# RWKV doubling levels: the modulation sum goes behind the add in the half slot of the second product

## What was changed

In the 24 half slots `dx1` to `dx6` the `mod_add` stands after the stage's add, and in the half slots that also hold a WLO (half 1) after that too. Work, tiles and semaphores are as before.

```diff
                 for half in range(2):
-                    for _ in range(mods_at(n, half)):
+                    behind = rw_stage(n, half)[1].startswith("dx")
+                    for _ in range(0 if behind else mods_at(n, half)):
                         mod_add(*divmod(q, KT))
                         q += 1
                     ld = rw_stage(n, half)[1].startswith("ld")
@@
                     elif kind == "norm":
                         norm_d(a)
+                    for _ in range(mods_at(n, half) if behind else 0):
+                        mod_add(*divmod(q, KT))
+                        q += 1
                     if half == 1 and ld:
                         split_lo(n + AHEAD)
```

## What the kernel has to compute

```python
c_act = jax.nn.silu(c)
mod = c_act @ w_mod[l] + b_mod[l]            # w_mod: 2048 x 12288
sh1, sc1, gt1, sh2, sc2, gt2 = [m[:, None, :] for m in jnp.split(mod, 6, axis=-1)]
h = x * (1.0 + sc1) + sh1
proj = h @ w_in[l]
...
def step(state, inp):                         # RWKV-7, one token
    r_t, w_t, k_t, v_t, a_t, b_t = inp
    sa = jnp.einsum('bhvk,bhk->bhv', state, a_t)
    state = (state * w_t[:, :, None, :] + sa[..., None] * b_t[:, :, None, :]
             + v_t[..., None] * k_t[:, :, None, :])
    return state, jnp.einsum('bhvk,bhk->bhv', state, r_t)
```

## The kernel as it stood

| | |
|---|---|
| time, median of 3 runs (lowest, highest) | 1390.85 us (1386.14, 1393.17) |
| span of the profiled execution | 1387.6 us |
| TensorE matmul busy | 1310.5 us (94%) |
| VectorE busy | 983.9 us (71%) |
| ScalarE busy | 564.8 us (41%) |
| chain that ended last | TensorE 77%, VectorE 12%, DMA 7%, issue 2%, ScalarE 2% |
| `mod_add` (L899) on VectorE, one of 118 in its largest group | 1278 ns |
| WLO (L880) on VectorE, one of 180 | 1222 ns |
| four RWKV units in the trace | about 193 to 400 us |

### Profiler output for the unedited kernel

One profiled execution on the slowest core, in us unless ns is written; L12 is line 12 of the kernel. 1 busy time (PEld: TensorE's weight loads), 2 busy tenths in 40 slices (PEclk: granted clock), 3 DMA queues, 4 the chain that ended last, 5 costly groups with the idle time before them and its releaser, 6 DMA issues.

```text
span 1387.6 us, 20251 instructions
## 1 busy us (share of the span) xinstructions
PE 1310.5 (94%) x7449; PEld 1133.3 (82%) x7449; DVE 983.9 (71%) x1273; ACT 564.8 (41%) x789; POOL 120.5 (9%) x208
## 2 busy tenths in 40 slices
PE   1988989999998999998999999999999999999996
PEld 1877888989787677787888888888888888888885
DVE  5677588887879878567788898756666566645456
ACT  1000533342433435444645455544545454333332
POOL 4332111101101110000001000000000000000000
PEclk9898999999999999999999999999999999999999
DMA  9999876757567665753788887666666657765653
GB/s 354 385 384 385 295 251 212 245 171 240 173 207 266 218 215 183 263 192 93 224 264 288 292 274 246 184 192 189 183 190 181 196 171 252 256 194 192 192 196 107
DMA packets 143199, 318.96 MB, mean 230 GB/s; under 512 B 12223, under 2 KB 19745, under 8 KB 142241
## 3 DMA queue, kind: packets, MB, share of 16 engines
q1 hardware_dynamic: 114672, 213.23, 47.7%
q0 software_dynamic: 28464, 104.89, 22.0%
HBM read 315.98 MB, written 2.10 MB: 229 GB/s over the span
## 4 chain that ended last, share of the span: by engine, by line
PE 77%; DVE 12%; DMA 7%; issue 2%; ACT 2%; POOL 0%; DVEq 0%; POOLq 0%; ACTq 0%
PE M L1506 43%; PE G L1506 33%; DMA MODA<-in_w_mod_dram 6%; DVE ACC L899 4%; DVE WLO L880 2%; DMA MODR<-in_w_mod_dram 1%; ACT WHI L542 1%; PE M L1683 1%; DVE SC L1174 0%; PE M L1789 0%; DVE SM L1172 0%; DVE SM L1186 0%; PE M L1924 0%; DVE X L1283 0%; POOL MODR L476 0%
## 5 line engine op out<-in xcount | busy, mean ns | idle before, releaser
L880 DVE TENSOR_TENSOR WLO<-RAW,WHI 128x1024 fp32r<-128x1024 f32 x180 | 218.9, 1222 | 150.8 <-ACT WHI L542 149.6
L1506 PE MATMUL G<-HH,WHI 128*128 128x512 f32 (+2 forms) x1376 | 310.1, 346 | 0.4 <-ACT WHI L542 0.4
L884 DVE TENSOR_TENSOR WLO<-RAW,WHI 128x1024 fp32r<-128x1024 f32 x174 | 212.1, 1222 | 112.3 <-ACT WHI L548 112.2
L542 ACT ACTIVATE WHI<-RAW 128x1024 fp32r<-128x1024 f32 x180 | 189.5, 1059 | 197.7 <-PE M L1506 126.8
L1506 PEld LDWEIGHTS G<-HH,WHI 128*128 128x128 f32 (+1 forms) x1376 | 231.7, 190 | 27.2 <-issue 3.7
L548 ACT ACTIVATE WHI<-RAW 128x1024 fp32r<-128x1024 f32 x174 | 183.3, 1057 | 164.8 <-PE G L1506 94.0
L1506 PE MATMUL G<-HH,WLO 128*128 128x256 f32 (+1 forms) x1040 | 193.9, 283 | 0.0
L1506 PE MATMUL M<-HH,WHI 128*128 128x512 f32 x704 | 176.3, 392 | 0.0
L1506 PEld LDWEIGHTS G<-HH,WLO 128*128 128x128 f32 (+1 forms) x1040 | 160.1, 190 | 6.9
L899 DVE SCALAR_TENSOR_TENSOR ACC<-MODR,SM,ACC 128x1024 f32<-128x1024 f32 x118 | 150.7, 1278 | 14.0 <-DMA MODR<-in_w_mod_dram 11.8
L1506 PE MATMUL G<-WHI,HH 128*128 128x512 f32 x448 | 150.9, 402 | 0.0
(11 more groups left out here) (299 smaller groups left out, 1456.0 us busy)
## 6 DMA issues: line engine op xcount, KB each, us to landing
RAW<-in_w_up_dram SPq DMA_DIRECT2D x176, 512.0 KB, 4.5
MODR<-in_w_mod_dram POOLq DMA_DIRECT2D x160, 512.0 KB, 5.3
RAW<-in_w_in_dram SPq DMA_DIRECT2D x88, 512.0 KB, 5.6
RAW<-in_w_down_dram SPq DMA_DIRECT2D x88, 512.0 KB, 4.4
MODA<-in_w_mod_dram POOLq DMA_DIRECT2D x32, 512.0 KB, 13.7
RAW<-in_w_out_dram SPq DMA_DIRECT2D x32, 512.0 KB, 4.5
X<-in_x_dram SPq DMA_DIRECT2D x2, 1024.0 KB, 8.2
XR<-in_x_dram POOLq DMA_DIRECT2D x2, 1024.0 KB, 6.2
```

The source lines that it names most:

```text
L542: act.activation(split_weights(n)[0], RAW[:, s, :, :], ACT.Copy).then_inc(hi_done, 1)
L880: dve.tensor_tensor(low, RAW[:, s, :, :], high.bitcast(f32), ALU.subtract).then_inc(lo_done, 1)
L884: dve.tensor_tensor(WLO[:, s, :, :], RAW[:, s, :, :], WHI[:, s, :, :].bitcast(f32), ALU.subtract).then_inc(lo_done, 1)
L1506: return pe.matmul(out_, l, r, start=start, stop=stop, skip_group_check=True)
```

## Measured

The edit cost 0.78% of the run time.

The changed kernel took 1399.76 us (median of seven runs, 1395.2 to 1405.12) against 1389.56 us for the kernel before (seven runs beside it). The ratio is 1.0078, with a 95% interval of 1.0057 to 1.0099: about 10 us slower. In a second comparison, later, it took 1398.26 us against 1388.65 us, ratio 1.0067 (1.0051 to 1.0084).

A forecast was written before the change was run, and what follows sets the result against it. The prediction took TensorE to bound the doubling levels, with VectorE just keeping up. Costs of about 1 us and about 4 us, less 1.5 us of old waits, gave about 3.5 us more: 1394 us, range 1388 to 1400 us.

The forecast's parts named there:

- the sum of costs: Whole kernel: about 1 us at levels 3 and 4, about 4 us behind level 6, less 1.5 us of old waits.
- The add doesn't come earlier: Doubling levels: in most, the add waits for the high part (units 0, 2) or second product (units 1, 3), so it stays.
- The small wait for the add: TensorE's wait for the add, 1.9 us in total over four units, in three places; 1.5 us of old waits was subtracted.
- Two sums in a row at levels 3 and 4: VectorE, levels 3 and 4: two sums follow each other, some 0.3 us new waiting in each of four places, about 1 us.
- Two sums in a row ahead of the masks of gram2: Behind level 6: sums of dx6 and gram2 precede the masks; 0.7 to 1.2 us for each of four units, about 4 us.
- The strongest way to the other side: Old waits for the add go, later waits for ScalarE take up the latency behind gram2; time ends near 1389 us.

## Looking back

### Why the prediction was right on the direction and wrong on the size

The forecast was 1394 us, some 3.5 us slower; the kernel became about 10 us slower (1399.76 us against 1389.56, ratio 1.0078, interval 1.0057 to 1.0099). Slower by over 0.5% had been given a chance of 0.18, within 0.5% one of 0.75. That 1399.76 still lies inside the range, by 0.24 us, is luck: the loss is about three times the one that was forecast. The main cause of the loss is that in the sixth doubling level the moved sum and the next stage's own sum follow each other on VectorE, ahead of masks that TensorE is waiting for: with these four sums moved alone the kernel took 1395.77 us against 1388.88, ratio 1.0044, or 6.1 us. The second cause is a reduction on TensorE that needs a moved sum at once: with only the two such sums moved it took 1392.41 us against 1388.88, ratio 1.0028, or 3.9 us. The step that failed is the sum of costs: it had no term for those reductions, and its term for the sixth level was too small, because it held neither the full delay nor the lower clock behind a wait.

- **The add doesn't come earlier.** The prediction said that in most levels the add hangs on something other than the moved sum. This held. In units 0 and 2 VectorE now idles for the high part in the place of the sum (1.32 us in the first level looked at, 0.43 to 1.74 us in eight places), and the low part and the add follow as before; in units 1 and 3 the add still starts behind the second product. With only the other 18 sums moved, which collide with nothing, the kernel took 1387.33 us against 1388.28, ratio 0.9995 (0.9981 to 1.0009). The small wait for the add did go, as assumed: 1.0 us of TensorE's products (the 1.9 us of the prediction is the same wait counted at the weight loads).
- **Two sums in a row at levels 3 and 4 cost about 1 us.** Too much. The prediction counted four places, but there are eight (two levels in four units), and in only two of them does TensorE newly wait for the mask of a first product: its wait for these masks, XI, rose from 0.4 to 0.7 us.
- **Two sums in a row ahead of the masks of gram2, the stage behind the sixth level, cost about 4 us.** The mechanism was right, the size too small. With these four sums moved alone, the way from the last add to the first mask grew by 5.0 us over the four units, TensorE's wait for the masks by 4.6 us, and the time by 6.1 us. At least part of what lies between is the clock: behind one of these waits the granted clock was 0.79 for 8 us, and the stretch that follows took 8.41 us instead of 6.87. With gram2's own sum moved to a half slot where VectorE idles, the same four moved sums cost nothing (1388.87 us against 1388.65, ratio 1.0003).
- **What was missing: the reductions.** The prediction followed the sums' slots on VectorE and TensorE's waits for the add and the masks, but not the other reader of a sum, which it thereby put at nothing. When the sums of a part of the modulation vector are all made, TensorE reduces the part with sixteen narrow products, and in two of the 24 places it does so in the very next half slot. It waits 0.9 us there, and then mostly runs at 1.2 GHz for some microseconds: the two moved sums cost 3.9 us, of which the waits are 1.8. In the changed kernel with each reduction one half slot later, their wait and the lower clock behind them were gone (1395.43 us against 1388.28, ratio 1.0049).
- **What was missing: the clock.** No term of the sum had it. Over fourteen profiles the lower clock followed eight of ten reductions that had to wait, and none of eighteen that had not. It also goes with the spread of the changed kernel (1395.2 to 1405.12 us): the profiles of two executions, 1393.8 and 1401.1 us long, have the same waits and differ by five stretches that are 1.5 to 1.8 us longer, each with a lower clock. One of these stretches, behind the state of unit 0, has a lower clock in the kernel before too (0.79 from 236 to 244 us).
- **The strongest way to the other side**, a time near 1389 us because later waits for ScalarE would take up the delay behind gram2, did not come. TensorE's wait for ScalarE's result behind gram2 is 1.1 us before and after the change, so it took up nothing. A kernel with gram2's own sum behind its masks shows what such a delay does instead: the wait for the masks fell to 0.9 us, and the next wait for VectorE, for the state, rose from 2.8 to 5.2 us (1396.59 us against 1388.28).

Not settled is why the clock falls behind a given wait in one execution and not in the next, and why it fell behind waits of 0.9 us for a sum but never behind the waits of 0.95 and 1.46 us for the masks of gram2 in units 0 and 2.

### What to carry to other kernels

A filler operation has two costs to look up when it is moved within an in-order queue: what stands behind it now (above all the next stage's fillers, since two in a row can exceed what one does not), and everyone who reads its result, on every engine. If an engine has idle time somewhere in each round, move the filler there and not to the other side of a neighbour: three sums per unit (those of `turn`, `gram` and `gram2`) put into half slots where VectorE waited for TensorE took about 5 us off (1382.91 us against 1388.65, ratio 0.9963), while swapping the order in place cost about 10. Where TensorE runs nearly without a gap, a new wait can cost about twice its length: here 4.6 us more of waiting for masks and 1.8 us for the reductions' sums, with 1.0 us less for the add, became about 10 us.

### What the runs showed of the hardware that was not expected

Waits of 0.9 to 1.7 us on TensorE, in a stretch that is otherwise packed, were often followed by a granted clock of 0.57 to 0.79 over 4 to 8 us, that is, part of the time at 1.2 GHz and the rest at 2.4; in the five stretches that were compared this took 1.5 to 1.8 us more. It came in some executions of one kernel and not in others: behind the reduction of unit 1 it was 1.00 in one profile and 0.79 in another of the same kernel. Over all profiles it came behind eight of ten reductions that waited 0.9 us and behind seven of ten waits of 1.7 us for the masks of gram2, and in the same places without such a wait it never came. The Trainium skill, page "TensorE: Matmul & The Clock Gate", section "What's actually happening", says that the slow clock is the default and that activity releases it. This case's traces agree with it as far as they go: in those places the clock was lower only behind waits of TensorE, and 1.00 in kernels without them. The sixteen narrow products of a reduction, with no wait ahead of them, left it at 1.00 (256 to 260 and 328 to 336 us, with the reductions one half slot later).
